# Sparse and latent attention on one core: the value product of the previous unit ahead of the transposes of this one

## The chip, the cores and the metric

The kernel runs on 1 core of one Trainium2 chip. The metric is the time of one execution on the device in microseconds (us). TensorE is PE in the profile (PEld: its weight loads), ScalarE ACT, VectorE DVE, GpSimd POOL, SyncE SP.

## The reference

Two decoder layers over 256 tokens of width 1024, in float32. Layer 0 mixes tokens by native sparse attention (16 heads of 64), layer 1 by multi-head latent attention (16 heads). After each comes a SwiGLU of inner width 2816; every sub-layer stands between two RMSNorms.

```python
for i in range(DEPTH):                       # DEPTH = 2
    u = rms_norm(h, ln_mix_pre[i])
    m = nsa_mixer(u, ...) if i == 0 else mla_mixer(u, ...)
    h = h + rms_norm(m, ln_mix_post[i])
    u = rms_norm(h, ln_ffn_pre[i])
    h = h + rms_norm(swiglu(u, ffn_w_gate[i], ffn_w_up[i], ffn_w_down[i]), ln_ffn_post[i])
# the core of each attention, per head:
    s = q @ k.T * scale
    p = masked_softmax(s, valid)
    o = p @ v
```

The sparse mixer has three branches: compressed keys, selected blocks and a window. With 256 tokens the selection takes every block and the window reaches over everything, so two branches have full causal attention with keys and values of their own, and the third works on 15 compressed keys.

## The kernel before

The whole trunk is one program, with an instruction stream written by hand for each engine and semaphores between them. Projections are float32 products out of three passes each: every weight tile is split by ACT into a rounded part (L273) and by VectorE into the rest (L281), and PE multiplies low by high, high by low and high by high (L289 to L291).

Each attention is cut into 4 turns (4 heads each) of 8 units. In a turn, unit n is head n mod 4 of token block n // 4: units 0 to 3 see 128 keys, units 4 to 7 see 256. Units are counted through, so unit 16 is unit 0 of turn 2. `attend` in the stream of each engine walks the units in 8 steps a turn:

- PE, step n (unit u): waits for the mask of unit u, multiplies the scores of unit u+2 (`scores`, L879), runs the first fill (products of the next group's projection, or of the output projection), transposes u's probabilities into a PSUM bank (`turn_probs`, L946, with transposes of the next group's queries or keys ahead of them, L994 and L1001), runs the middle fill, multiplies the values of unit u-1 (`values`, L899), does the work on compressed keys in the sparse attention (n = 3: L909, n = 5: L916, n = 6: L922), and runs the last fill.
- ACT, step n: copies u's transposed probabilities from PSUM to the tile pT (`probs`, L1388 and L1389; the record's line is that of the helper `copy`, L1306), copies the next group's transposes, computes the two Exp, or one, of unit u+2 (`exps`, L1371), then its split of a weight tile for that step.
- DVE, step n: adds the mask of unit u and takes the minimum (`masked`, L1771), factors and sums of finished blocks, the rotation of the next queries, and its splits.

`values` of unit u-1 waits for the copy of u-1; `turn_probs` of u waits for the Exp of u. The middle fill, `fill(n, 1)`, is empty but in one step of each attention, where it transposes the first piece of the output (`turn_piece`, L534; step 0 of turn 2 in the sparse attention, step 1 of turn 2 in the latent one). ACT's copy of that piece is L540, DVE's rest of it L546. Behind the last step, `output` multiplies the values of unit 31 and goes on with the output projection. pT has two halves, used in turn; the transposes alternate between banks 2 and 3.

Of the kernel before, what the change touches and what calls it, by code (L numbers as in the profile page):

```python
# [103 lines left out]
def trunk(nc, x, positions, inv_freq, gains, pre_gains, lat_gain, nsa_w_in, pe_k, pe_v, w1_k, w1_v, w2_k, w2_v, nsa_w_out,  # L104
          mla_w_in, w_q_up, w_kv_up, mla_w_out, w_gate_up, w_down, out):
    with ExitStack() as ctx:
# [5 lines left out]
        def sem(name):  # L112
            if name not in sems:
                sems[name] = ctx.enter_context(nc.semaphore(name))
            return sems[name]
# [627 lines left out]
        def _(pe):  # L743
# [117 lines left out]
            def scores(m, unit):  # L861

                nsa = m == "nsa"
                branches, rows_ = (2, P) if nsa else (1, DK)
                turn, n = divmod(unit, UNITS)
                t, i = divmod(n, QUAD)
                if i == 0:
                    pe.wait_ge(sem(f"{m}_qT"), turn * T * 2 + 2 * (t + 1))
                    if not nsa:
                        pe.wait_ge(sem("mla_kT"), turn * T * 2 + 2 * (t + 1))  # L870
                keys = (t + 1) * P
                q = queries[m][turn % 2][0:rows_, i, t * P:(t + 1) * P]
                dst = bank[n % 2][:, 0:branches * keys]
                if nsa:
                    k = kT[0:rows_, turn, :].rearrange("p (b s) -> p b s", b=2)[:, :, 0:keys]
                    dst = dst.rearrange("p (b s) -> p b s", b=2)
                else:
                    k = mkT[0:rows_, turn % 2, i, 0:keys]
                pe.matmul(dst, q, k, start=True, stop=True).then_inc(sem(f"{m}_scores"), 1)  # L879

            def values(m, unit):

                nsa = m == "nsa"
                turn, n = divmod(unit, UNITS)
                t, i = divmod(n, QUAD)
                pe.wait_ge(sem(f"{m}_probsT"), unit + 1)
                if nsa and unit == QUAD:
                    pe.wait_ge(sem("nsa_out"), 1)
                if i == 0 and turn > 0:

                    pe.wait_ge(sem("nsa_taken" if nsa else "mla_out"), turn * T + t - (1 if nsa else 0))
                for b in range(2 if nsa else 1):
                    for kt in range(t + 1):
                        p = pT[:, n % 2, (b * (t + 1) + kt) * P:(b * (t + 1) + kt + 1) * P]
                        if nsa:
                            v = vsw[:, kt, b, turn * HD:(turn + 1) * HD]
                        else:
                            v = mv[:, kt, turn * KVW + i * HD:turn * KVW + (i + 1) * HD]
                        last = pe.matmul(bank[4 if t == 0 else 7][:, b * KVW + i * HD:b * KVW + (i + 1) * HD],  # L899
                                         p, v, start=kt == 0, stop=kt == t)  # L900
                last.then_inc(sem(f"{m}_values"), 1)

            def cmp_scores(turn):
                if turn > 0:
                    pe.wait_ge(sem("cmp_taken"), turn * T)
                for t in range(T):
                    for i in range(QUAD):
                        at_ = t * 64 + i * NCMP
                        last = pe.matmul(bank[5][:, at_:at_ + NCMP], queries["nsa"][turn % 2][:, i, t * P:(t + 1) * P],  # L909
                                         kcT[:, turn * NCMP:(turn + 1) * NCMP], start=True, stop=True)  # L910
                last.then_inc(sem("cmp_scores"), 1)

            def cmp_turn(turn):
                pe.wait_ge(sem("cmp_exp"), turn + 1)
                for t in range(T):
                    last = pe.transpose(bank[5][0:CROWS, (1 + t) * P:(2 + t) * P], cs[:, t, 0:CROWS], ident[:])  # L916
                last.then_inc(sem("cmp_turned"), 1)

            def cmp_values(turn):
                pe.wait_ge(sem("cmp_probsT"), turn + 1)  # L920
                for t in range(T):
                    last = pe.matmul(bank[5][:, t * KVW:(t + 1) * KVW], cT[:, t * P:(t + 1) * P], vbd[:, turn, :], start=True,  # L922
                                     stop=True)
                last.then_inc(sem("cmp_values"), 1)

            def attend(m, turn, fill):


                nsa = m == "nsa"
                branches = 2 if nsa else 1  # L930

                def turn_probs(n):
                    t, i = divmod(n, QUAD)
                    if turn < TURNS - 1 and 2 <= n < (6 if nsa else UNITS):

                        if nsa:
                            pe.wait_ge(sem("nsa_qT"), (turn + 1) * T * 2 + n - 1)
                        elif n in (4, 5):
                            pe.wait_ge(sem("mla_kT"), (turn + 1) * T * 2 + n - 3)
                        else:  # L940
                            pe.wait_ge(sem("mla_qT"), (turn + 1) * T * 2 + (n - 1 if n < 4 else n - 3))
                    if turn < TURNS - 1:
                        turn_next(m, turn + 1, n)
                    pe.wait_ge(sem(f"{m}_exp"), turn * UNITS + n + 1)
                    for b in range(branches * (t + 1)):
                        last = pe.transpose(bank[2 + n % 2][:, b * P:(b + 1) * P],  # L946
                                            places[m][(turn * UNITS + n) % 3][:, b * P:(b + 1) * P], ident[:])
                    last.then_inc(sem(f"{m}_turned"), 1)

                for n in range(UNITS):  # L950
                    unit = turn * UNITS + n
                    pe.wait_ge(sem(f"{m}_masked"), unit + 1)
                    if unit + 2 < TURNS * UNITS:
                        scores(m, unit + 2)
                    fill(n, 0)
                    turn_probs(n)
                    fill(n, 1)
                    if unit > 0:
                        values(m, unit - 1)
                    if nsa:  # L960
                        if n == 3:
                            cmp_scores(turn)
                        if n == 5:
                            cmp_turn(turn)
                        if n == 6:
                            cmp_values(turn)
                    fill(n, 2)

            def turn_next(m, turn, n):

                if m == "nsa":
                    if n == 0:
                        pe.wait_ge(sem("nsa_roped"), turn + 1)
                    if n < 4:
                        turn_queries(m, turn, n, turned_at(n))
                else:
                    if n == 0:
                        pe.wait_ge(sem("mla_roped"), turn + 1)
                    if n < 2 and turn > 1:

                        pe.wait_ge(sem("mla_kT"), turn * T * 2 - 1 + n)
                    if n == 2:
                        pe.wait_ge(sem("mla_kv_out"), (turn + 1) * 2 * T)
                    if n % 4 < 2:
                        turn_queries(m, turn, n // 4 * 2 + n % 2, turned_at(n))
                    else:
                        turn_keys(turn, n // 4 * 2 + n % 2, turned_at(n))
# [213 lines left out]
            for turn in range(TURNS - 2):  # L1201
                attend("nsa", turn, q_fill(turn))
            for turn in range(TURNS - 2, TURNS):
                attend("nsa", turn, early_output(NSA_OUT, "nsa", 0, turn))
# [16 lines left out]
            for g in range(1, 3):  # L1221
                for half in range(2):
                    n, width = MLA_IN + 2 * g + half, IN_WIDTHS[g]
# [68 lines left out]
            for turn in range(TURNS - 2):  # L1292
                attend("mla", turn, up_fill(turn))
# [891 lines left out]
```

## Time and profile before

| | us |
|---|---|
| median of 3 runs | 720.13 (717.53 to 721.34) |
| the profiled execution | 720.99 |
| its span in the trace | 719.3 |
| PE busy | 687.6 |
| DVE busy | 415.7 |
| ACT busy | 395.7 |
| sparse attention, steps of the units | about 78 to 173 in the span |
| latent attention, steps of the units | about 428 to 506 in the span |

Times in the trace count from the start of the span. A row of a timeline is a run of equal instructions of one engine: its start, its length, engine and line, operation, what it writes and reads, its size, and in brackets the idle time of the engine before it, with what ended that. The recorded length of a PE instruction holds the way through the array, so the next one can start some 0.2 us before the recorded end. A float32 product has two records.

### The profile page before, as it was taken

The numbers are of one execution on the slowest core, as the hardware profiler recorded it, in microseconds if no ns is written. First come the engines' busy times: TensorE is split into PE (matmuls) and PEld (weight loads), VectorE is DVE, ScalarE is ACT, GpSimd is POOL, SyncE is SP. The second block draws the span as 40 slices with busy tenths as digits, with TensorE's granted clock in tenths as the row PEclk, the third lists the DMA queues.
The fourth block names the chain that finished last, engine by engine and source line by source line (L and its number), as shares of the span: only waits on it lengthen the run. The fifth ranks groups of instructions, "written<-read, shape, count | busy, mean of one in ns | idle before, by whom it ended". The sixth has DMA issues, their size and how long they took to land. (4 is left out here: it accounts for less than half of the span.)

```text
span 719.3 us, 9969 instructions
## 1 busy us (share of the span) xinstructions
PE 687.6 (96%) x3553; PEld 576.6 (80%) x3553; DVE 415.7 (58%) x866; ACT 395.7 (55%) x779; POOL 13.2 (2%) x36
## 2 busy tenths in 40 slices
PE   5999899999999999999998999999999999999996
PEld 4888788778778888888887998877878888888885
DVE  4786545777665555455458675454575444445555
ACT  5785646677564344433366576685673334444443
POOL 5000000000000000000000000000000000000000
PEclk9999999999999999999999999997999999999999
DMA  8854305113355555555553353524227554445431
GB/s 299 285 155 124 92 4 176 59 60 118 102 191 176 175 178 185 201 196 195 201 161 120 100 158 125 176 67 133 96 91 243 191 175 176 175 175 175 175 117 58
DMA packets 54481, 108.92 MB, mean 151 GB/s; under 512 B 2273, under 2 KB 16657, under 8 KB 54449
## 3 DMA queue, kind: packets, MB, share of 16 engines
q1 hardware_dynamic: 53536, 105.73, 43.9%
q0 software_dynamic: 912, 2.78, 1.3%
q8 instruction: 18, 0.29, 0.2%
q14 instruction: 15, 0.11, 0.1%
HBM read 107.46 MB, written 1.05 MB: 151 GB/s over the span
## 5 line engine op out<-in xcount | busy, mean ns | idle before, releaser
L281 DVE TENSOR_TENSOR w_lo<-raw,w_hi 128x2048 fp32r<-128x2048 f32 (+6 forms) x111 | 207.8, 1887 | 71.7 <-ACT w_hi L273 71.5
L289 PE MATMUL bank<-w_hi,act_lo 128*128 128x512 f32 (+4 forms) x504 | 198.6, 394 | 5.4 <-DVE w_lo L1885 3.9
L291 PE MATMUL bank<-w_hi,act_hi 128*128 128x512 f32 (+4 forms) x504 | 189.4, 376 | 0.0
L290 PE MATMUL bank<-w_lo,act_hi 128*128 128x512 f32 (+4 forms) x504 | 189.3, 376 | 0.0
L273 ACT ACTIVATE w_hi<-raw 128x2048 fp32r<-128x2048 f32 (+6 forms) x111 | 174.1, 1589 | 10.0 <-PE bank L291 8.9
L289 PEld LDWEIGHTS bank<-w_hi,act_lo 128*128 128x128 f32 x504 | 95.9, 190 | 25.1 <-issue 7.7
L290 PEld LDWEIGHTS bank<-w_lo,act_hi 128*128 128x128 f32 x504 | 96.1, 191 | 17.5 <-issue 1.9
L291 PEld LDWEIGHTS bank<-w_hi,act_hi 128*128 128x128 f32 x504 | 95.7, 190 | 17.1
L1306 ACT ACTIVATE hidT_hi<-bank 128x512 fp32r<-128x512 f32 x20 | 12.0, 598 | 164.0 <-PE bank L768 164.0
L1728 DVE TENSOR_TENSOR hidT_lo<-bank,hidT_hi 128x512 fp32r<-128x512 f32 x20 | 13.8, 691 | 130.1 <-ACT hidT_hi L1306 130.1
L289 PE MATMUL bank<-w_hi,hidT_lo 128*128 128x512 f32 x160 | 63.3, 396 | 0.0
L290 PE MATMUL bank<-w_lo,hidT_hi 128*128 128x512 f32 x160 | 63.3, 396 | 0.0
L291 PE MATMUL bank<-w_hi,hidT_hi 128*128 128x512 f32 x160 | 63.3, 395 | 0.0
L899 PE MATMUL bank<-big,pT 128*128 128x64 f32 x288 | 42.2, 276 | 2.9 <-ACT pT L1306 2.8
L899 PEld LDWEIGHTS bank<-big,pT 128*128 128x128 f32 x288 | 39.1, 200 | 5.2 <-ACT pT L1306 5.1
L1371 ACT ACTIVATE s_sb<-s_sb,smin 128x128 f32<-128x128 f32 (+1 forms) x66 | 29.5, 448 | 18.4 <-DVE smin L1771 18.3
L289 PE MATMUL bank<-w_hi,part_lo 128*128 128x384 f32 (+2 forms) x96 | 34.2, 357 | 2.9 <-DVE part_lo L1935 1.4
L1306 ACT ACTIVATE pT<-bank 128x256 f32<-128x256 f32 (+2 forms) x64 | 25.6, 400 | 18.8 <-PE bank L946 18.5
L291 PEld LDWEIGHTS bank<-w_hi,hidT_hi 128*128 128x128 f32 x160 | 30.1, 188 | 7.3
L290 PEld LDWEIGHTS bank<-w_lo,hidT_hi 128*128 128x128 f32 x160 | 30.1, 188 | 7.1
L289 PEld LDWEIGHTS bank<-w_hi,hidT_lo 128*128 128x128 f32 x160 | 30.1, 188 | 7.1
L1321 ACT ACTIVATE pT<-bank,stats 128x256 f32<-128x256 f32 x44 | 19.0, 474 | 25.6 <-PE bank L291 25.6
(214 smaller groups left out, 915.3 us busy)
## 6 DMA issues: line engine op xcount, KB each, us to landing
raw<-in_w_gate_up SPq DMA_DIRECT2D x44, 1024.0 KB, 5.2
raw<-in_w_down SPq DMA_DIRECT2D x22, 1024.0 KB, 4.9
raw<-in_nsa_w_in SPq DMA_DIRECT2D x5, 1024.0 KB, 6.3
raw<-in_w_q_up SPq DMA_DIRECT2D x8, 576.0 KB, 3.9
raw<-in_nsa_w_out SPq DMA_DIRECT2D x4, 1024.0 KB, 5.4
raw<-in_mla_w_out SPq DMA_DIRECT2D x4, 1024.0 KB, 5.2
raw<-in_mla_w_in SPq DMA_DIRECT2D x4, 768.0 KB, 4.5
raw<-in_nsa_w_in SPq DMA_DIRECT2D x6, 384.0 KB, 3.3
```

Of the source, the lines that this page charges most:

```text
L273: ins = act.activation(hi[:, cols], raw[s][:, cols], ACT.Copy)
L281: ins = dve.tensor_tensor(lo[:, cols], raw[s][:, cols], hi[:, cols].bitcast(F32), ALU.subtract)
L289: pe.matmul(dst, a_lo, b_hi, start=start, stop=False)
L290: pe.matmul(dst, a_hi, b_lo, start=False, stop=False)
L291: return pe.matmul(dst, a_hi, b_hi, start=False, stop=stop)
L899: last = pe.matmul(bank[4 if t == 0 else 7][:, b * KVW + i * HD:b * KVW + (i + 1) * HD], p, v, start=kt == 0, stop=kt == t)
L1306: return act.activation(dst, src, ACT.Copy)
L1321: act.activation(silu[:, t, :], bank[t][:, 0:FB], ACT.Silu, scale=pre_scale(s, t)) \
L1371: ins = act.activation(v, v, ACT.Exp, bias=smin[:, unit % 3, b:b + 1], scale=-1.0, accum_out=rsum[:, t, i, b + 1:b + 2])
L1728: dve.tensor_tensor(lo[:].rearrange("p c s -> p (c s)"), bank[2][:], hi[:].rearrange("p c s -> p (c s)").bitcast(F32), ALU.subtract) \
```

## The change

In the loop over the steps in PE's `attend`, the call of `values` for the previous unit and the middle fill are moved ahead of `turn_probs` of the unit at hand. No instruction is added, removed or changed, and the streams of the other engines are the same.

```diff
--- before.py
+++ after.py
@@ -953,10 +953,10 @@
                     if unit + 2 < TURNS * UNITS:
                         scores(m, unit + 2)
                     fill(n, 0)
-                    turn_probs(n)
-                    fill(n, 1)
                     if unit > 0:
                         values(m, unit - 1)
+                    fill(n, 1)
+                    turn_probs(n)
                     if nsa:
                         if n == 3:
                             cmp_scores(turn)
```

## Rows read from the trace of the kernel before

**Rows 1.** The page: busy us of TensorE (PE), and its clock in 40 slices.

```profile
PE 687.6 (96%) x3553; PEld 576.6 (80%) x3553; DVE 415.7 (58%) x866; ACT 395.7 (55%) x779; POOL 13.2 (2%) x36
...
PEclk9999999999999999999999999997999999999999
```

**Rows 2.** Busy time by stretch: us, PE, PEld, DVE, ACT, POOL (records), clock, DMA.

```profile
78.00:173.00 95.00, 89.38 (x610) 75.03 (x609) 60.50 (x255) 63.06 (x202) 0.00 (x0) 0.98 0.24 78
...
428.00:506.00 78.00, 72.86 (x420) 63.94 (x419) 39.15 (x145) 52.93 (x157) 0.00 (x0) 0.91 0.41 131
...
106.94:110.36 3.42, 3.42 (x15) 3.24 (x16) 1.74 (x9) 2.15 (x7) 0.00 (x0) 0.50 0.58 160
...
455.10:458.52 3.42, 3.42 (x14) 3.29 (x14) 1.23 (x1) 2.54 (x9) 0.00 (x0) 0.50 1.05 397
...
492.65:502.89 10.24, 10.06 (x32) 7.92 (x33) 6.84 (x25) 6.36 (x20) 0.00 (x0) 0.50 0.41 118
```

**Rows 3.** Line L899 (values): what it waited for, us and times.

```profile
  ACT pT L1306: 7.9, 15
```

**Rows 4.** Timeline, step 5: start, us, engine, line, out<-in, size, records.

```profile
97.18 0.60 PE L946 MATMUL bank<-ident,big 128*128 128x128 f32 x4
...
97.62 1.00 PE L899 MATMUL bank<-big,pT 128*128 128x64 f32 x8
...
97.82 0.60 ACT L1306 ACTIVATE pT<-bank 128x512 f32<-128x512 f32 x1 [1.23 <-PE bank L946]
```

**Rows 5.** Timeline, units 15 and 16: PE, then ACT.

```profile
131.79 0.70 PE L879 MATMUL bank<-big,qT 128*128 128x256 f32 x2 [0.76 <-DVE smin L1771]
...
132.71 0.44 PE L946 MATMUL bank<-ident,s_sb 128*128 128x128 f32 x2
...
133.01 0.63 PE L534 MATMUL bank<-ident,u 128*128 128x128 f32 x4
...
133.47 1.00 PE L899 MATMUL bank<-big,pT 128*128 128x64 f32 x8
...
134.31 0.65 PE L879 MATMUL bank<-big,qT 128*128 128x256 f32 x2
...
132.56 0.57 ACT L1306 ACTIVATE pT<-bank 128x512 f32<-128x512 f32 x1
...
134.12 0.36 ACT L1306 ACTIVATE pT<-bank 128x256 f32<-128x256 f32 x1
...
134.90 0.40 ACT L1371 ACTIVATE s_sb<-s_sb,smin 128x128 f32<-128x128 f32 x1 [0.15 <-DVE smin L1771]
...
135.69 0.57 ACT L540 ACTIVATE act_hi<-bank 128x512 fp32r<-128x512 f32 x1
```

**Rows 6.** Timeline, end of the sparse attention.

```profile
170.84 1.96 PE L899 MATMUL bank<-big,pT 128*128 128x64 f32 x16
...
170.04 0.19 ACT L1371 ACTIVATION_READ_ACCUMULATOR s_sb<-s_sb,smin 128x1 f32 x1
...
170.14 0.57 ACT L1306 ACTIVATE pT<-bank 128x512 f32<-128x512 f32 x1
...
171.04 0.60 ACT L1306 ACTIVATE pT<-bank 128x512 f32<-128x512 f32 x1 [0.33 <-PE bank L946]
```

**Rows 7.** Timeline, latent attention, copy and values of unit 18.

```profile
478.72 0.27 ACT L1306 ACTIVATE pT<-bank 128x128 f32<-128x128 f32 x1
...
479.04 0.43 PE L899 MATMUL bank<-big,pT 128*128 128x64 f32 x2 [0.66 <-ACT pT L1306]
```

**Rows 8.** Timeline, PE's waits ahead of two falls of the clock.

```profile
104.64 0.70 PE L879 MATMUL bank<-big 128*128 128x256 f32 x2 [0.75 <-DVE smin L1771]
...
106.77 1.84 PE L899 MATMUL bank<-big,pT 128*128 128x64 f32 x8 [0.78 <-ACT pT L1306]
...
491.51 0.43 PE L899 MATMUL bank<-big,pT 128*128 128x64 f32 x2 [0.67 <-ACT pT L1306]
...
492.83 1.22 PE L879 MATMUL bank<-big 96*128 96x256 f32 x2 [0.88 <-DVE smin L1771]
```

## The prediction

> **What bounds the kernel now.** I read first the busy rows and the clock row of the page, then a table by stage, then the waits of the touched lines, then the timelines of TensorE (PE) and ScalarE (ACT) around each wait. PE is busy for 687.6 of 719.3 us and its clock row is full but for one digit [rows 1]. So every us that PE loses is paid, unless PE would have waited there anyway. The change touches only the two attention stages: PE idles there for 95.00 - 89.38 = 5.6 us (sparse attention, 78 to 173) and 78.00 - 72.86 = 5.1 us (latent attention, 428 to 506) [rows 2]. Its clock is at 2.4 GHz except in three stretches at 1.2 GHz, 3.42, 3.42 and 10.24 us long [rows 2]. The line of the values has 15 waits for the copies of ACT, 7.9 us with the weight loads' share counted too [rows 3]: ACT is already late in places.
>
> **The edit.** Nothing is added or removed. Call turn(n) the transposes of unit n's probabilities (L946, with the transposes of the next group, L994 or L1001, ahead of them), copy(n) ACT's move of them from PSUM to pT (L1389), values(n) the multiplication (L899). Order before: scores(n+2), fill, turn(n), values(n-1), fill. Order after: scores(n+2), fill, values(n-1), turn(n), fill. So turn(n) no longer stands between turn(n-1) and values(n-1), to cover copy(n-1); and turn(n), hence copy(n), comes later by the length of values(n-1). The middle fill holds only the transposes of the first output piece (L534), in one step of each attention; they now come ahead of turn(n). VectorE writes what they wait for ahead of the next unit's mask, so that wait is met by then.
>
> **Can anything be gained?** The idea would be that PE fills with values(n-1) a wait that turn(n) has for exps(n). ACT's code excludes it: exps(n) is issued in round n-2, then that round's split, and only then copy(n-1). In the trace copy(30) begins at 170.14, behind the last record of exps(31) at 170.04 [rows 6]. What values(n-1) waits for is always later than what turn(n) waits for. I set the gain at nothing; were it wrong at one place, it would be worth one idle, as the 0.66 or 0.76 us in the rows [rows 5, 7].
>
> **An ordinary step costs nothing.** Turn(5), four transposes, goes from 97.18 to 97.62: 0.44 of issue time; two transposes are half, 0.22. Values of a late block (8 records) are 0.84 to 0.87, of an early block half. Copy(5) starts 0.04 behind the end of turn(5) (97.78) and takes 0.60 [rows 4]. Where products, compressed scores or compressed values lie between turn(n-1) and values(n-1), they hide 0.04 + 0.60 + 0.05. That holds for some two thirds of the 64 units. The rest, by places (each next place is counted from where the last one left PE):
>
> 1. Unit 15/16, 131 to 138. Now: scores at 131.79, L994, turn(16) at 132.71, four piece transposes at 133.01, values(15) at 133.47, next scores at 134.31 (0.84 later). Copy(15) runs 132.56 to 133.13 [rows 5]. After: PE stands from 132.2 to 133.18, then values 0.87, pieces 0.43, L994 0.22, turn(16) 0.22: next scores at 134.9, 0.6 late. Turn(16) ends at 135.1 by its record, and copy(16) leaves 134.12 for 135.14. Behind it in ACT's queue are exps(18) and the piece copy (135.69) [rows 5], and on that hang VectorE's piece subtraction and, behind it, mask(19), for which PE's scores of step 19 wait: all 1.0 late. Copy(18) then holds values(18), now behind nothing but scores. At the compressed scores of unit 19 I get +1.2.
> 2. Unit 7/8, 104 to 109. Values(7) wait for copy(7) until 106.77 [rows 8] either way, and L994 and turn(8), 0.44 together, come behind instead of into the idle time: +0.4. No later idle takes it back before 131, since masks and Exp follow from PE.
> 3. Units 20 to 25: copy(20) ends 0.33 behind the new place of values(20); copy(23), held by its own turning, costs 0.47; copy(24) 0.2. Sum +1.0. (What units 28 and 29 lose in the same way goes into the waits for the last mask.)
> 4. End of the sparse attention. Now values(30) and (31) run as one block of 16 from 170.84, with copy(31) 171.04 to 171.64 hidden under the first half [rows 6]. After: values(30) 170.77 to 171.63, turn(31) recorded until 172.25, copy(31) until 172.89, values(31) at 172.95 instead of 171.71: +1.2.
> 5. Latent attention, units 6 and 7 and units 14 and 15: copy(6) ends 0.4 behind the new place of values(6), and ACT's copies of keys and values behind it, for which PE waits, follow: 2 x 0.43 = +0.9.
> 6. Latent units 16 to 18: pieces and turn(17) now come behind values(16), so copy(17) is 0.5 late, and the piece copy, the split and copy(18) with it. PE already waits 0.66 for copy(18) [rows 7]: it waits as long again from a later start, and turn(19) follows: +0.85.
> 7. Latent units 23 to 27: copy(23), with only one scores between, +0.43, which ACT's split and VectorE hand on to mask(26); then turn(28) behind the late values(27), +0.44: +0.9.
> 8. End of the latent attention: as 4 with copies of 0.38 and two transposes: +0.4.
>
> Sum: 1.2 + 0.4 + 1.0 + 1.2 + 0.9 + 0.85 + 0.9 + 0.4 = 6.9 us. Nothing behind takes it back: output projection, FFN and the rest run PE-bound, weight loads of SyncE follow the splits and were on time. No DMA or queue of SP or POOL is moved.
>
> **The clock.** The fall at 106.94 came behind idles of 0.75 and 0.78, that at 492.65 behind 0.67 and 0.88 [rows 8]. After, PE idles 0.76 and then 1.0 at 131 to 133, more than either. I expect one more stretch at 1.2 GHz there. Its price from the rows: 8 value records take 1.00 at 2.4 GHz and 1.84 at 1.2 [rows 4, 8], so 3.42 us of dense work lose up to 1.7; with waits inside I take +1.0. Bounds: 0; three new stretches, 5.1; and below nothing, -5.1, if the 10.24 us stretch isn't entered.
>
> The profiled execution took 720.99 us (span 719.3 and 1.7 around it), so 728.9 for it; against the median of 720.13 that is **728.0**.
>
> A rule of the Trainium skill bears on whether the wait really holds the turning back. PE stands idle for 0.66 us before the value matmuls at 479.04 with output products queued behind them [rows 7]. The page PSUM — Partial Sum Buffer, section Engine vs sequencer instructions, says that TensorE may overlap a weight load with running matmuls but starts and completes matmuls in program order, and that ScalarE and VectorE are strictly first in, first out. By that, the sum stands; could the queue run turn(n) past waiting values, the result would be 720.1. The row agrees with the page.
>
> **Rivals.**
> - *The delays are absorbed.* PE waits for a mask or copy soon after places 1, 2, 5, 6 and 7 anyway. If ACT and VectorE there are paced by their own splits and not by PE, only 4, 8 and half of 3 stay: 1.2 + 0.4 + 0.5 = 2.1, 722.2. For it: ACT's split lies in front of copy(18) [rows 7]. Against: ACT waited for nothing between 134.12 and 135.69 but once, 0.15 us, so a late copy(16) must be handed on [rows 5].
> - *The clock falls more.* Waits of 0.4 to 0.9 come to steps 6, 7, 16 to 19 and 24 of the latent attention, beside the ones that are there. With three new stretches instead of one: 720.1 + 6.9 + 5.1 = 732.1.
> - *Faster.* The places of the waits move against the clock's stretches. If the long one at 492.65 is not entered, because values(23) and values(24) break up the idles of 0.67 and 0.88, 5.1 us come back; with the absorbed sum, 720.1 + 2.1 - 5.1 = 717.1. It decides from the point where PE no longer stands twice in a row right before 492.65, as it does in [rows 8]. Against: the change lengthens them.
>
> **How the numbers follow.** Forecast with one new stretch or none, 0.70; absorbed, 0.15; more falls, 0.11; faster, 0.04. A measurement of this kernel can tell about 0.5%, 3.6 us, from no change. Slower by more: 0.81, the forecast and the falls; within: 0.16, the absorbed case and most of the faster one; faster by more: 0.03, since even 717.1 lies inside. The range goes from the absorbed sum, 722.0, to 734.0, two us over the case of more falls, for sums of step times read to 0.1 us.
>
> **What would show it.** Right: PE's wait for pT before L899 grows from 7.9 to over 15 us and the waits before L946 shrink; an idle of about 1 us before the values of unit 15; values(31) of each attention alone, 0.6 to 0.9 us behind their turning, no longer in a block of 16 or 8; FFN stages as long as before. Wrong: values waits as before, or the same idle in the attentions (5.6 and 5.1 us), or a changed length outside 78 to 506. Most exposed are the clock, and steps 3 and 7, where small shifts are added up.

## The result and the profile after

The changed kernel takes 727.24 us (median of 4 runs, 725.81 to 728.11) against 720.51 us for the kernel before in the same comparison. The ratio is 1.0096 with a 95% interval of 1.0074 to 1.0118: 6.7 us slower. The profiled execution took 725.81 us, its span is 724.1, so it is 4.8 us longer than the one of before and the fastest of its four.

The page, and the same table by stage as [rows 1, 2] (columns as there; the last two are the stretches at 1.2 GHz):

```profile
span 724.1 us, 9969 instructions
...
PE 685.4 (95%) x3553; PEld 572.6 (79%) x3553; DVE 415.8 (57%) x866; ACT 396.6 (55%) x779; POOL 13.2 (2%) x36
...
PEclk9999998999999999999999999998999999999999
```

```profile
78.00:178.00 100.00, 90.64 (x608) 74.83 (x607) 60.65 (x255) 63.30 (x202) 0.00 (x0) 0.97 0.23 75
433.00:511.00 78.00, 69.99 (x424) 60.67 (x423) 39.12 (x145) 53.88 (x158) 0.00 (x0) 0.96 0.40 131
106.76:113.59 6.83, 6.60 (x30) 6.35 (x31) 4.16 (x22) 3.84 (x14) 0.00 (x0) 0.50 0.68 234
499.29:506.12 6.83, 6.10 (x18) 4.22 (x18) 4.23 (x15) 4.64 (x13) 0.00 (x0) 0.50 0.47 154
```

PE has the same work but less of the span: 685.4 of 724.1 against 687.6 of 719.3. It idles 9.4 us in the sparse attention (100.00 - 90.64) and 8.0 in the latent one (78.00 - 69.99), where it was 5.6 and 5.1. In the attentions the clock is low in two stretches of 6.83 us each, together 13.7 us against 17.1 in [rows 2]. One more stretch reaches over the end of each span, behind the last product (from 721.16 here, from 717.93 before, where the prediction counted three in all); it costs PE nothing.

First what line L899, the values, waited for in the changed kernel:

```profile
  ACT pT L1306: 27.9, 41
  DVE act_lo L546: 2.5, 3
  issue: 2.1, 6
```

Then line L946, the turning: before, its longest wait for an Exp and who waited for it; in the changed kernel, where its list of waits is empty:

```profile
  ACT big L1371: 1.1, 4
...
who waited for it (us, times):
  ACT pT L1306: 18.5, 18
```

```profile
its engine sat idle before it (us, times) until:
who waited for it (us, times):
  ACT pT L1306: 26.8, 28
```

[rows 3] had 7.9 us in 15 waits; now it is 27.9 in 41 (PE's and the weight loads' share together), and the turning waits for nothing any more (its waits for `act_lo`, DVE's rest of the first piece, 1.9 us before, now show at the values). Both are what the prediction asked for. The last row is the new order seen from ACT: it stood idle before a copy 28 times in place of 18, since the turning now ends later by the values in front of it.

Unit 15/16, to be read against [rows 5], PE and then ACT:

```profile
133.73 0.70 PE L879 MATMUL bank<-big,qT 128*128 128x256 f32 x2 [0.80 <-DVE smin L1771]
135.12 1.10 PE L899 MATMUL bank<-big,pT 128*128 128x64 f32 x8 [0.69 <-ACT pT L1306]
136.07 0.61 PE L534 MATMUL bank<-ident,u 128*128 128x128 f32 x4
136.51 0.38 PE L994 MATMUL bank<-ident,big 128*64 128x128 f32 x2
136.73 0.38 PE L946 MATMUL bank<-ident,s_sb 128*128 128x128 f32 x2
136.95 0.60 PE L879 MATMUL bank<-big,qT 128*128 128x256 f32 x2
```

```profile
134.50 0.57 ACT L1306 ACTIVATE pT<-bank 128x512 f32<-128x512 f32 x1
...
137.15 0.38 ACT L1306 ACTIVATE pT<-bank 128x256 f32<-128x256 f32 x1 [1.00 <-PE bank L946]
...
138.46 0.58 ACT L540 ACTIVATE act_hi<-bank 128x512 fp32r<-128x512 f32 x1
```

PE stands 0.69 before values(15), counted from a recorded end that lies some 0.2 behind the moment at which the engine is free; pieces, L994 and turn(16) follow. Copy(16) starts at 137.15, ACT having stood 1.00 for PE; the piece copy comes at 138.46. In [rows 5] they were 134.12 and 135.69. Of the 3.0 and 2.8 us between, 1.9 were there at the scores ahead (131.79 and 133.73); the place itself adds 1.1 and 0.8.

The end of the sparse attention, against [rows 6]: no block of 16 records, but turn(31) between the halves and copy(31) bare behind it.

```profile
174.78 1.08 PE L899 MATMUL bank<-big,pT 128*128 128x64 f32 x8
175.69 0.61 PE L946 MATMUL bank<-ident,s_sb 128*128 128x128 f32 x4
176.98 1.10 PE L899 MATMUL bank<-big,pT 128*128 128x64 f32 x8 [0.69 <-ACT pT L1306]
```

```profile
176.33 0.60 ACT L1306 ACTIVATE pT<-bank 128x512 f32<-128x512 f32 x1 [1.70 <-PE bank L946]
```

Where the time came from, by starts of `scores` in the two traces (differences count from the start of each span):

| | before | after | later by |
|---|---|---|---|
| sparse unit 10 | 104.64 | 104.86 | 0.2 |
| 12 | 111.77 | 113.82 | 2.1 |
| 18 | 131.79 | 133.73 | 1.9 |
| 22 | 141.87 | 144.92 | 3.1 |
| 28 | 155.30 | 159.37 | 4.1 |
| 30 | 160.33 | 164.25 | 3.9 |
| end of values(31) | 172.79 | 178.09 | 5.3 |
| latent unit 0 | 428.25 | 433.58 | 5.3 |
| 8 | 448.19 | 453.28 | 5.1 |
| 10 | 451.81 | 457.29 | 5.5 |
| 12 | 458.99 | 462.75 | 3.8 |
| 18 | 472.54 | 476.55 | 4.0 |
| 22 | 480.76 | 485.53 | 4.8 |
| end of values(31) | 505.94 | 510.81 | 4.9 |
| span | 719.3 | 724.1 | 4.8 |

Between the attentions and behind them nothing changes. The jump at units 10 to 12 holds the 6.83 us stretch in place of a 3.42 one; half of the difference, 1.7 us, is the clock's. Whether the swap made it longer isn't shown: in the trace of e5 below, which has the order of before there, the clock is low from 106.86 to 113.68 too. The drop at latent units 10 to 12 is the stretch at 455.10 that isn't there, and at the end of the latent attention the slow stretch is 6.83 us long in place of 10.24. So the 4.9 us of the last rows hold the waits of both attentions less what a clock low for 3.4 us less gave back.

### The profile page after: what moved, and what is told of

Its sections match the earlier page's. It is cut to its first block, busy times and chain, and to the rows that moved or that the text cites. A ratio compares the mean times of both kernels' runs of the same rounds, so it can differ in the third digit from the quotient of the medians.

```text
span 724.1 us, 9969 instructions
## 1 busy us (share of the span) xinstructions
PE 685.4 (95%) x3553; PEld 572.6 (79%) x3553; DVE 415.8 (57%) x866; ACT 396.6 (55%) x779; POOL 13.2 (2%) x36
## 4 chain that ended last, share of the span: by engine, by line
PE 78%; ACT 10%; DVE 8%; issue 2%; DMA 1%; DVEq 0%; SPq 0%; ACTq 0%
PE bank L289 22%; PE bank L291 22%; PE bank L290 21%; PE bank L899 3%; PE bank L879 3%; DVE w_lo L281 2%; ACT w_hi L273 2%; ACT act_hi L497 2%; PE bank L946 2%; PE bank L768 1%; ACT s_sb L1371 1%; ACT pT L1306 1%; PE bank L994 1%; PE bank L909 1%; DMA raw<-in_nsa_w_in 1%
## 5 line engine op out<-in xcount | busy, mean ns | idle before, releaser
L273 ACT ACTIVATE w_hi<-raw 128x2048 fp32r<-128x2048 f32 (+6 forms) x111 | 174.1, 1589 | 10.2 <-PE bank L291 9.1
L899 PEld LDWEIGHTS bank<-big,pT 128*128 128x128 f32 x288 | 40.6, 199 | 23.6 <-ACT pT L1306 18.2
L899 PE MATMUL bank<-big,pT 128*128 128x64 f32 x288 | 43.6, 280 | 10.2 <-ACT pT L1306 9.7
```

Of the source, the lines that this page charges most:

```text
L273: ins = act.activation(hi[:, cols], raw[s][:, cols], ACT.Copy)
```

## The experiments

Two theories. The first is the prediction's: a step loses by the swap where the copy of the previous unit stands bare in PE's path, place by place. The rival: the loss is something else, a price of every swapped step, ACT's load, or the clock alone.

Since single executions of this program differ by the clock, the table also gives the *clock loss*: span times (1 - mean granted clock), the time that dense work would lose, as the median over a kernel's executions. It is an upper figure: it also holds the slow stretch at the end of the span, where PE has no work, 0.7 us in the profiled execution of before and 1.5 in that of the changed kernel. The experiments ran in three comparisons, e1 to e4, e5 to e8 and e9 to e12, with 28, 35 and 23 executions of before. Over these the clock loss of before runs from 4.3 to 10.8 us and its time from 716.7 to 722.6; a line through each group gives 0.85, 0.71 and 0.70 us of time for 1 us of loss, with 0.6 to 0.75 us of scatter left. Its median loss was 7.9, 9.3 and 7.9; the median of time less loss was 712.4, 712.3 and 712.4. So the ratio says what a kernel costs, and the last column, within that limit, what its waits and work cost with the clock taken out.

| | median us | ratio to before (95%) | clock loss | median of time less clock loss |
|---|---|---|---|---|
| before, beside e1 to e4 | 720.46 | | 7.9 | 712.4 |
| before, beside e5 to e8 | 720.40 | | 9.3 | 712.3 |
| before, beside e9 to e12 | 719.94 | | 7.9 | 712.4 |
| changed kernel | 727.24 | 1.0096 (1.0074 to 1.0118) | 10.2 | 717.3 |
| e1 sparse only | 724.20 | 1.0056 (1.0037 to 1.0075) | 8.0 | 716.3 |
| e2 latent only | 721.51 | 1.0013 (0.9994 to 1.0032) | 7.9 | 713.7 |
| e3 bare steps | 727.26 | 1.0103 (1.0072 to 1.0134) | 10.2 | 717.8 |
| e4 filled steps | 720.46 | 0.9997 (0.9977 to 1.0017) | 9.3 | 711.9 |
| e5 last steps | 720.81 | 1.0000 (0.9982 to 1.0018) | 7.2 | 713.6 |
| e6 values last | 717.28 | 0.9958 (0.9942 to 0.9975) | 5.4 | 712.3 |
| e7 before, copies in pieces | 723.94 | 1.0044 (1.0023 to 1.0066) | 9.4 | 715.4 |
| e8 before, idle filled | 719.14 | 0.9981 (0.9962 to 1.0001) | 5.7 | 713.3 |
| e9 changed, copies in pieces | 735.62 | 1.0218 (1.0191 to 1.0245) | 14.7 | 721.4 |
| e10 changed, idle filled | 725.34 | 1.0072 (1.0047 to 1.0098) | 5.8 | 720.0 |
| e11 values last, compressed behind | 720.02 | 1.0002 (0.9986 to 1.0019) | 10.1 | 710.0 |
| e12 latent units 16 to 28 | 721.65 | 1.0023 (1.0006 to 1.0040) | 7.9 | 713.9 |

### Which attention (e1, e2)

The edits are shown shortened, here and below: the call of `values` keeps its condition.

```diff
                     fill(n, 0)
+                    if nsa:          # e1; e2: if not nsa
+                        values(m, unit - 1), fill(n, 1), turn_probs(n)
+                    else: turn_probs(n), fill(n, 1), values(m, unit - 1)
```

> The swap in the sparse attention alone. Theory (exposed copies, place by place): the four places there, 1.1 + 0.9 + 1.4 and the turning behind values(7), 0.4, so about 3.8 us over before, 724.3, up to 1.7 more where an additional stretch of the clock at 1.2 GHz falls behind units 7 and 8. Rival (the delays of the first attention are what the second one takes back or doubles): the whole 6.7 us or next to nothing. In the trace the scores of latent unit 0 start 3.8 to 5.3 us later than the 428.25 of before, and everything behind keeps that distance.

> The swap in the latent attention alone. Theory: 0.4 + 0.4 + 0.85 + 0.9 + 0.4 = 3.0 us of waits, 723.5; the stretches at 1.2 GHz may be one shorter, as in the changed kernel (6.8 us in place of 10.2 and none at 455), then 1.7 to 3.4 less, 720 to 722. Rival: unchanged (720.5) whatever the clock does, since ACT sets the pace there. The trace must say which: end of values(31) against 505.94 with the length of the slow stretches taken out.

Measured: +3.7 us and +1.1 us (the interval of the second reaches down to no change). The sparse attention loses what the theory says; in the trace of e1 the end of values(31) is 1.4 us further behind than the scores of unit 30, as in the changed kernel. The latent attention loses a third of the 3.0. Neither is the whole 6.7, and together they make 4.8: about 2 us appear only with both, and so does the larger clock loss (10.2 against 8.0 and 7.9). Less clock loss the sum fits: 3.9 + 1.3 against 4.9.

In e2's trace the latent attention ends 0.99 us late, 0.60 of it there from its start. The stretch at 1.2 GHz moved from 455.10, where PE works densely, to 475.70, where it waits for ACT. Its absence takes the scores from 1.00 late at unit 11 to 1.00 early at unit 12, and its presence costs little: from unit 19 to 22 they fall back by 1.16 us, where the changed kernel loses 0.83 at full clock. So in this trace the moved stretch hides some 1.7 us of waits. The columns are those of [rows 2]:

```profile
455.10:458.52 3.42, 3.18 (x20) 3.15 (x21) 1.67 (x4) 3.10 (x12) 0.00 (x0) 1.00 1.05 402
475.70:479.10 3.40, 3.40 (x15) 2.49 (x13) 1.37 (x5) 2.63 (x9) 0.00 (x0) 0.50 0.79 273
```

### Which steps (e3, e4)

```diff
+                    filled = turn < TURNS - 2 and (2 <= n <= 5 if nsa else 2 <= n <= 4)
+                    if not filled:   # e3; e4: if filled
+                        values(m, unit - 1), fill(n, 1), turn_probs(n)
+                    else: turn_probs(n), fill(n, 1), values(m, unit - 1)
```

> The swap in all steps except those that have products before and behind (turns 0 and 1, steps 2 to 5 of the sparse and 2 to 4 of the latent attention, 14 steps of 64). Theory: the loss is all in bare steps, so the same as the changed kernel, +6.7 us (727.2 within 1). Rival (every swapped step costs something, such as a weight load that is no longer hidden): 50 of 64 steps, +5.2.

> The swap in those 14 steps alone. Theory: the copy is hidden under products, +0.0 to +0.3 us, 720.5. Rival (every step costs): 14 of 64, +1.5 us, 722.

Measured 727.26, the changed kernel's time, and 720.46, that of before. The price is in the bare steps. The rival of a price in each step is ruled out by e4, though narrowly in time (722 would be a ratio of 1.0021, the interval ends at 1.0017) and clearly less clock loss (711.9, where before has 712.4 and this rival asks for some 713.9); the six executions of e3 alone couldn't do it, since 5.2 us lies at the edge of their interval. In filled steps the swap even gains a little: in e4's trace the latent scores of unit 4 are 0.56 late and those of unit 8 0.39. One such step, first of before and then of e4, from the last product in front to the first behind:

```profile
442.64 0.34 PE L291 MATMUL bank<-w_hi,part_hi 128*128 128x384 f32 x1
442.82 0.38 PE L1001 MATMUL bank<-ident,big 128*96 128x128 f32 x2
443.04 0.27 PE L946 MATMUL bank<-ident,s_sb 128*128 128x128 f32 x1
443.14 0.33 PE L899 MATMUL bank<-big,pT 128*128 128x64 f32 x2
443.29 0.42 PE L289 MATMUL bank<-w_hi,part_lo 128*128 128x384 f32 x1
```

```profile
443.14 0.34 PE L291 MATMUL bank<-w_hi,part_hi 128*128 128x384 f32 x1
443.32 0.33 PE L899 MATMUL bank<-big,pT 128*128 128x64 f32 x2
443.49 0.38 PE L1007 MATMUL bank<-ident,big 128*96 128x128 f32 x2
443.70 0.27 PE L946 MATMUL bank<-ident,s_sb 128*128 128x128 f32 x1
443.73 0.42 PE L289 MATMUL bank<-w_hi,part_lo 128*128 128x384 f32 x1
```

Before, 0.65 us lie between the starts of the two products (442.64 to 443.29); in e4, 0.59 (443.14 to 443.73). The product starts 0.03 behind the start of the transpose in front of it, but 0.15 behind that of the value product, which has two records. This is one step; that such a gain comes again, step by step, in the steps with products behind the turning is seen in the starts of scores, and it is what the prediction's "costs nothing" left out.

### The last steps (e5)

```diff
+                    if unit == TURNS * UNITS - 1:
+                        values(m, unit - 1), fill(n, 1), turn_probs(n)
```

> The swap in the last step (unit 31) of both attentions alone. Theory: copy(31) stands bare behind its turning, +1.4 in the sparse attention (as the changed kernel shows) and +0.4 in the latent one, 1.8 us, 722.3. Rival (the wait for VectorE behind it hides it): unchanged, 720.5. In the trace the values of sparse unit 31 end about 1.3 us later than in before, and the scores of the latent attention as much.

Measured 720.81: unchanged within the interval, where 1.8 was expected. The trace has the delay: the scores of unit 30 start 1.73 us late and the end of values(31) is 3.67 late, so 1.9 us more lie between them than in before. In the latent attention it is 3.73 and 3.94, 0.2 more, where 0.4 was sized. A stretch at 1.2 GHz begins at 175.1, right behind the new wait; the columns are again those of [rows 2]:

```profile
175.10:178.50 3.40, 3.40 (x17) 3.21 (x16) 1.05 (x5) 1.10 (x3) 0.00 (x0) 0.50 0.64 201
```

It begins 1.36 us before the end of values(31) (172.79 + 3.67 = 176.46), so up to half of that, 0.7 of the 1.9, is the clock's; 1.2 are left for the wait, as sized. Over the 12 runs the clock loss is 7.2 against 9.3 for before beside it; less clock loss the kernel is 1.3 us slower (713.6 against 712.3). Whether the 2 us of clock came back by chance or by the edit, these runs don't tell: the trace shows the wait, the times don't, and the place is settled by its trace alone.

### The copy itself (e7, e9)

```diff
-                    copy(pT[:, n % 2, 0:width], bank[2 + n % 2][:, 0:width]).then_inc(...)
+                    for c in range(0, width, 64):
+                        ins = copy(pT[:, n % 2, c:c + 64], bank[2 + n % 2][:, c:c + 64])
+                    ins.then_inc(...)
```

> Before with every copy(n) cut into pieces of 64 columns (2 to 8 instructions in place of 1), so that it takes some 0.1 to 0.5 us longer; nothing else. Theory: in the order of before the copy is covered by turn(n+1), so most of it is free: under +3 us, and that where ACT sets the pace. To be read beside the same edit on the changed order. Rival (ACT's load is what counts, not the order): the same addition in both orders.

> The changed kernel with every copy(n) cut into pieces of 64 columns, the same edit that made before 3.5 us slower (723.9 against 720.4). Theory (in the changed order the copy of a bare step stands open in PE's path): it costs clearly more here, 6 to 10 us over the changed kernel's 727.2, so 733 to 737. Rival (ACT's load counts, not the order): +3.5 here too, 730.7.

The same lengthening of ACT's work costs 3.5 us in the order of before and 8.4 in the changed one (735.62 - 727.24). At the end of the sparse attention in e9, the 8 pieces of copy(31) take 1.04 where one took 0.60, and PE stands 1.13 in place of 0.69:

```profile
180.33 1.04 ACT L1306 ACTIVATE pT<-bank 128x64 f32<-128x64 f32 x8 [1.70 <-PE bank L946]
```

```profile
181.42 1.10 PE L899 MATMUL bank<-big,pT 128*128 128x64 f32 x8 [1.13 <-ACT pT L1306]
```

That is the theory at its plainest, at this one place: what the copy is longer, 0.44, the wait is longer. The totals say less. e7's 3.5 is above the 3 that was expected at most. And most of the gap between 3.5 and 8.4 is the clock: e9 loses 4.5 us more to it than the changed kernel (14.7 against 10.2), e7 no more than before (9.4 against 9.3). Less clock loss the pieces cost 4.1 in the changed order (721.4 - 717.3) and 3.1 in that of before (715.4 - 712.3), and the waits of L899 for pT grow by 8.9 (27.9 to 36.8) and by 6.1 (7.9 to 14.0). With 5 executions of e9 and 4 of the changed kernel, 1 us is not clear of scatter. So of the longer copies a large part is paid in either order, and the totals don't refute the rival (ACT's load alone) for this edit. The swap itself gives ACT no work.

### The clock (e8, e10)

```diff
+        # e8, in before: values(6) twice, turn(8) x4; latent values(7) x3, values(24) x6, turn(25) x6
+        # e10, in the changed kernel: scores(10) x4, scores(18) x2, values(6), values(14) twice;
+        #      latent scores(10), (18), (21) x3, (27) x4, values(24) x5
```

The repeated instructions write the same results again, ahead of the semaphore that hands them on.

> Before with PE work repeated in its idle time: values(6) of the sparse attention twice, turn(8) four times, latent values(7) three times, values(24) and turn(25) six times, about as long as the idles there (0.75, 0.78, 0.83, 0.88, 0.67). Results are the same. Theory (idle time in front of a stretch at 1.2 GHz is what brings it): one to three of the four stretches go or get shorter, 0.5 to 5 us faster, 716 to 720. Rival (the stretches have nothing to do with these idles): the clock's share as before and 0 to +1 us by the repeated work.

> The changed kernel with scores or values repeated in its idle time (units 6, 10, 14, 18 of the sparse attention, 10, 18, 21, 24 and 27 of the latent one). The waits stay, only PE's idle in them is filled. Theory (of the 6.7 us some 2 are the clock, which falls more often because PE idles more): the clock's loss, 10.2 us by span times 1 minus the mean clock, comes down to 6 or 7 and the time to 724 to 726. Rival (the waits alone are the 6.7 us): 727 or more by the repeated work.

Both did as the theory said. e8 loses 5.7 us to the clock, before beside it 9.3, and e8 is 1.3 us faster in spite of more work (the interval just reaches 1); e10 loses 5.8 in place of 10.2 and takes 725.34, 1.9 us less than the changed kernel. The repeated work has a price: less clock loss e8 is 1.0 us longer than before, e10 2.7 longer than the changed kernel. The evidence is in the executions taken together: e8's losses run from 2.9 to 7.2, those of before from 4.3 to 10.8; e10's six from 2.9 to 5.8, the changed kernel's four from 8.0 to 10.9. No single trace shows it. In the stretch from 103 to 113 us, where the profiled executions of before and of the changed kernel fell to 1.2 GHz, e8 and e10 run at full clock, but so does e2, which has nothing filled there; all three have a slow stretch at 83 us instead. First e8's row, then e10's, then e2's:

```profile
103.00:113.00 10.00, 9.73 (x68) 8.17 (x66) 7.32 (x33) 4.91 (x17) 0.00 (x0) 1.00 0.29 102
```

```profile
103.00:113.00 10.00, 9.52 (x65) 8.01 (x63) 7.06 (x32) 5.18 (x18) 0.00 (x0) 1.00 0.35 108
```

```profile
103.00:113.00 10.00, 8.30 (x54) 6.63 (x52) 7.26 (x32) 4.97 (x17) 0.00 (x0) 1.00 0.32 101
```

So about 5 of the 6.7 us are the waits themselves (717.3 against 712.4 less clock loss), and up to 2 are the clock's. That the swap brings this additional loss rests on few executions, the changed kernel's four (8.0 to 10.9) and e3's six (7.2 to 10.9), beside 86 of before with a median of 7.9.

### Latent units 16 to 28 (e12)

```diff
+                    if not nsa and 16 <= unit <= 28:
+                        values(m, unit - 1), fill(n, 1), turn_probs(n)
```

> The swap in latent units 16 to 28 alone (places 6 and 7 of the prediction, foretold at 0.85 and 0.9). Theory after the swap in the latent attention alone (+1.1 in all): the waits of 0.85 and 0.5 are there in the trace, less 0.05 to 0.07 for each of the filled steps, +0.8 to +1.2 us at equal clock, 721.4. Rival (ACT paces those steps and takes nothing from the order): unchanged, 720.4.

Measured +1.7 us (721.65 against 719.94), +1.5 less clock loss, a little above the 0.8 to 1.2 expected. In its trace the scores of unit 22 come 0.84 us later than those of unit 18 did (place 6, foretold 0.85). PE waits for copy(18):

```profile
479.93 0.43 PE L899 MATMUL bank<-big,pT 128*128 128x64 f32 x2 [1.04 <-ACT pT L1312]
```

1.04 in place of the 0.66 of [rows 7]. Of place 7 the trace shows one shift at full clock: the scores of unit 26 start 0.98 late (490.50), those of unit 27 1.45 late (491.74), so 0.47 of the 0.9. Behind that the slow stretch is 3.4 us shorter than in before, worth up to 1.7, and the end of values(31) is only 0.94 late; what place 7 adds there can't be told from the clock.

### The other way round (e6, e11)

```diff
                     turn_probs(n)
                     fill(n, 1)
-                    if unit > 0: values(m, unit - 1)
                     (compressed scores, transposes, values of n = 3, 5, 6)
                     fill(n, 2)
+                    if unit > 0: values(m, unit - 1)
```

In e11 the compressed transposes and values (n = 5, 6) stay behind the values.

> The opposite edit: values(n-1) go behind turn(n), the work on compressed keys and the last fill, to the end of the step. Theory (a copy needs cover, and ACT is late in 14 units): the 0.8, 0.3, 0.2, 0.7 and 0.7 us that PE stands for copies in before go in part, -1 to -2 us, 719; where PE would next wait for a mask the gain is less. Rival (before has cover enough, PE then waits for masks instead): unchanged, 720.5. Slower only if values(31), which still stand bare behind values(30), lose their cover.

> As the kernel with the values at the end of the step (717.3), but the transposes and values of the compressed keys (n = 5 and 6) stay behind the values, where they do not wait for ACT's Exp of the compressed scores: in that kernel PE stood 0.99, 0.46 and 1.33 us there. Theory: 1 to 2 us under it, 715.5 to 716.5, so 0.6% under before. Rival (values of the next turn or VectorE's sums take it up): 717.3.

e6 takes 717.28 us, 0.9958 of before (0.9942 to 0.9975): faster than both kernels. Its clock loss is 5.4 where before beside it had 9.3. But its time less clock loss is that of before, 712.3. Its gain is the clock's. L899 waits little less for its copies (6.9 us in place of 7.9), and the compressed transposes wait 6.3 us, loads counted too, for the Exp of the compressed scores, where they waited 1.7 in before; what makes up for this the traces don't say. The gain of 1 to 2 us that was expected from the copies is not what made it faster. e11 takes the waits at L916 away and is 2.4 us shorter less clock loss, yet it takes 720.02 (before: 719.94), where 715.5 to 716.5 was expected, since its clock loss is 10.1 and not 7.9. What L916 waited for in e6, and the mean clock of the profiled executions of e6 and e11:

```profile
  ACT big L1383: 6.3, 6
```

```profile
core 0: 716.1 us, clock 0.992
```

```profile
core 0: 718.1 us, clock 0.986
```

Why e11 falls to 1.2 GHz more often, I can't say; e11 with its idle filled wasn't tried.

## Why the prediction was right

The forecast was 728.0 in 722.0 to 734.0, slower by over 0.5% with 0.81; it is 727.24. Not each part held.

- *The bound and the sign.* Held. ACT's order puts copy(n-1) behind exps(n), so the swap has nothing to cover: L946 had small waits before and has none now, and L899 waits 41 times.
- *Sparse attention, 3.8 us.* Held: 3.7 by e1. By places: unit 15/16 +1.1 for 1.2; units 20 to 27 +1.0 for 1.0; the end +1.4 for 1.2. Place 2 is +1.9 for 0.4 in the profiled execution, of it 1.7 the clock's longer stretch (half of 3.42), which by e5 need not be the swap's.
- *Latent attention, 3.05 us.* Too large: 1.1 by e2. Place 5 has its 0.4 twice (5.1 to 5.5 in the table, and again at unit 18) and place 6 its 0.84. Three sizes are wrong. Place 7, 0.9 by adding small shifts up, shows one of 0.46 at full clock (0.47 in e12). Place 8 is 0.2 for 0.4 by e5. And "an ordinary step costs nothing" is not quite so: the steps with products behind the turning give a little back, in the changed kernel 5.34 to 5.02 late from latent unit 2 to 9, 3.76 to 3.54 from unit 12 to 17, some 0.8 us over the stage. The shifts in the changed kernel's trace add up to about 1.8 us; that e2 took only 1.1 (1.3 less clock loss) fits its moved slow stretch in the profiled execution, and is otherwise open.
- *The clock, +1.0.* Right in sign and near in size over the runs (10.2 against 7.9 of loss; up to 2 us), wrong in its place: the profiled execution has no fall at 131 to 133 (e3's has one, at 133.0), a longer one at 106.76, and in the attentions 3.4 us less at 1.2 GHz than before. Where in one execution the clock falls was not foretold; the trend over several was.
- *The rivals.* Absorbed delays (722.2) did not come: the waits of places 1, 5 and 6 are in the trace at their size or nearly. More falls of the clock at the price of 5.1 us (732.1) and the faster case did not come either.

Less clock loss the change costs 4.9 us where 6.9 were added up; by the same measure the clock brings 1.8 more where 1.0 was taken; and the kernel before took 720.51 in the comparison and not 720.13. So the waits were sized 2.0 too high, nearly all of it in the latent attention, and the two others 0.8 and 0.4 too low. That the total is only 0.8 off is in part luck; the mechanism is not.

## What to carry to other kernels

Between a transfer through another engine and its consumer there must be work of at least the transfer's length; count it per step, and look at the steps without filling work first, above all the last, which has nothing behind it. Before a wait is "covered" by moving work, look in the other engine's program order which of the two waits ends first. And price added idle time twice, as the wait and as what the clock takes after it.

## What the hardware showed that was not expected

- Short idles of PE were paid again by the clock. The ones filled in e8 are 0.67 to 0.88 us long. Filling such idles with repeated products took 4.4 us from the clock loss of the changed kernel and 1.9 us from its time (e10); in the kernel before it took 3.6 us from the clock loss and 1.3 us from the time (e8).
- The clock loss differs between executions of one kernel from 4.3 to 10.8 us, which is most of the scatter of 716.7 to 722.6 us. A kernel with 2.4 us less of waits and work (e11) can come out even.
- The order on PE has a price of its own. In the step shown above, the same instructions took 0.65 us between two products with the values last and 0.59 with the values first.
